# Depthwise convolution of a conformer branch moved from GpSimd to VectorE, as one product and one sum per channel tile

**Trace summary.** The page is one execution under the profiler, slowest core; times in us unless marked ns, Lnnn a source line. Parts: engine busy times, 40 slices in busy tenths (PEclk is TensorE's granted clock), DMA queues, the critical chain, the costliest instruction groups (busy, mean ns, idle before and its releaser), DMA issues.

```text
span 867.1 us, 7928 instructions; the slowest of 8 cores (849.2 to 867.1 us)
## 1 busy us (share of the span) xinstructions
PE 706.7 (82%) x3022; PEld 469.2 (54%) x3022; DVE 614.9 (71%) x403; ACT 523.1 (60%) x449; POOL 401.9 (46%) x262
## 2 busy tenths in 40 slices
PE   6779997991799901989999989797987979879875
PEld 4568874661456601645556556555645656556553
DVE  2434665894489900679989987787967889788776
ACT  3354354762476800576678876776767767767575
POOL 0002893499999987314506442505315045052342
PEclk9899997996899955899999999989999999999997
DMA  8969997995498910599999999999999999999992
GB/s 237 307 218 314 346 318 283 320 344 217 155 322 298 293 49 0 180 327 342 367 302 347 347 347 328 346 342 350 328 348 344 342 333 348 343 344 331 347 332 66
DMA packets 38444, 254.73 MB, mean 294 GB/s; under 512 B 4545, under 2 KB 4867, under 8 KB 8451
## 3 DMA queue, kind: packets, MB, share of 16 engines
q1 hardware_dynamic: 37232, 250.10, 85.1%
q10 hardware_dynamic: 1175, 4.13, 1.7%
HBM read 253.69 MB, written 0.52 MB: 293 GB/s over the span
## 4 chain that ended last, share of the span: by engine, by line
POOL 41%; PE 27%; issue 8%; DVE 8%; ACT 8%; DMA 6%; SPq 2%; ACTq 0%; POOLq 0%; DVEq 0%
POOL conv L639 9%; POOL conv_tap L638 9%; PE bank L1306 8%; PE bank L1307 7%; PE bank L1308 7%; DVE w_low L1031 7%; ACT w_high L742 6%; DMA kv_x<-xt_all_dram 4%; POOL f_sum L701 3%; POOL f_tap L702 3%; POOL f_tap L700 3%; POOL f_sum L699 3%; PE bank L1320 2%; DMA loc_x<-xt_loc_dram 2%; PE bank L1321 2%
## 5 line engine op out<-in xcount | busy, mean ns | idle before, releaser
L1031 DVE TENSOR_TENSOR w_low<-w_raw,w_high 128x2048 fp32r<-128x2048 f32 x223 | 528.8, 2392 | 141.1 <-ACT w_high L742 139.8
L742 ACT ACTIVATE w_high<-w_raw 128x2048 fp32r<-128x2048 f32 x223 | 424.2, 1912 | 182.4 <-PE bank L1308 147.9
L699 POOL TENSOR_TENSOR f_sum<-f_near,par 128x256 f32<-128x256 f32 x11 | 26.6, 2416 | 228.1 <-ACT f_near L950 228.1
L1306 PE MATMUL bank<-w_high,h_high 128*66 128x512 f32 x176 | 74.6, 424 | 33.6 <-DVE w_low L1031 33.5
L1306 PE MATMUL bank<-w_high,loc_high 128*66 128x512 f32 (+1 forms) x224 | 93.0, 415 | 1.1 <-DVE w_low L1031 1.0
L1307 PE MATMUL bank<-w_low,loc_high 128*66 128x512 f32 (+1 forms) x224 | 90.2, 403 | 0.0
L1308 PE MATMUL bank<-w_high,loc_low 128*66 128x512 f32 (+1 forms) x224 | 90.1, 402 | 0.0
L1320 PE MATMUL bank<-w_high,u_pair 128*128 128x512 f32 x176 | 75.4, 428 | 12.0 <-DVE w_low L1031 11.2
L639 POOL TENSOR_TENSOR conv<-conv,conv_tap 128x264 f32<-128x264 f32 x60 | 79.0, 1317 | 4.7
L1320 PE MATMUL bank<-w_high,h_pair 128*128 128x512 f32 x176 | 72.0, 409 | 11.0 <-DVE w_low L1031 10.7
L638 POOL TENSOR_TENSOR conv_tap<-c_near,par 128x264 f32<-128x264 f32 x60 | 74.3, 1239 | 4.6
(11 more groups left out here) (184 smaller groups left out, 1001.5 us busy)
## 6 DMA issues: line engine op xcount, KB each, us to landing
w_raw<-w_up_dram SPq DMA_DIRECT2D x88, 1024.0 KB, 32.5
w_raw<-w_in_dram SPq DMA_DIRECT2D x63, 1024.0 KB, 10.3
w_raw<-w_down_dram SPq DMA_DIRECT2D x40, 1024.0 KB, 32.3
w_raw<-w_out_dram SPq DMA_DIRECT2D x16, 1024.0 KB, 14.2
w_raw<-w_attn_o_dram SPq DMA_DIRECT2D x8, 1024.0 KB, 6.2
w_raw<-w_conv_o_dram SPq DMA_DIRECT2D x8, 1024.0 KB, 12.2
x_tok<-x_all_dram SPq DMA_DIRECT2D x4, 1024.0 KB, 17.0
w_raw<-w_down_dram SPq DMA_DIRECT2D x16, 256.0 KB, 15.7
```

Of the source, the lines that this page charges most:

```text
L699: pool.tensor_tensor(f_sum[:, :, :], f_near[:, :, 1:1 + OWN], tap(1), ALU.mult)
L742: act.activation(high, w_raw[s][:, :], ACT.Copy).then_inc(high_split, 1)
L1031: dve.tensor_tensor(low[:, :], raw[:, :], high, ALU.subtract).then_inc(low_split, 1)
L1306: pe.matmul(ps, high[:, k0 + kk, :], wh, start=start, stop=False)
```

**Starting point.**

| | us |
|---|---|
| median of 3 runs | 869.77 |
| lowest and highest run | 869.27, 881.15 |
| span of the profiled execution, slowest core (core 4) | 867.1 |
| spans of the 8 cores | 849.2 to 867.1 |
| busy on core 4: PE, VectorE, ScalarE, GpSimd | 706.7, 614.9, 523.1, 401.9 |

**Task.**

```
h  = rmsnorm(x);  z = h @ w_in + b_in          # 2048 -> q, k, v, u|ug (2 x 1024), gates (2 x 2048)
a  = attention(q, k, v) @ w_attn_o             # 8 heads over all 512 positions
c  = u * sigmoid(ug)
c  = depthwise_conv(c, conv_dw_w, conv_dw_b)   # 31 taps over the tokens, 1024 channels
c  = silu(layernorm(c)) @ w_conv_o             # layernorm over the channels
x  = x + (sigmoid(g_a) * a + sigmoid(g_c) * c) @ w_out
h2 = rmsnorm(x);  gt, val = split(h2 @ w_ffn_up)
x  = x + (silu(dwconv3(gt)) * val) @ w_ffn_down
y  = rmsnorm(x)
```

**Patch.** The 122 products and additions on GpSimd go away. VectorE does the work for one channel tile at a time with two instructions. The first is a tensor_tensor product of 66 x 31 = 2046 elements: its first input is an access pattern over c_near with step 1 in both dimensions, so that row t is the 31 neighbours of output t, and its second is the tile's 31 weights, repeated for each row. The second is a tensor_reduce that sums each row of 31. They stand behind the splits of i = 17 to 24 (tiles 0 to 3) and i = 34 to 41 (tiles 4 to 7), one instruction behind each split. GpSimd keeps the addition of the bias. The root and rotation of q now stand at the head of GpSimd's list. The buffer of the product, conv_prod (8 KB per partition), takes the place of one slot of the ring, so N_KV goes from 6 to 5 for the whole kernel.

```diff
-N_KV = 6
+N_KV = 5
...
-Q_ROOT_TAP = 12
+CONV_AT = (17, 34)
...
+        conv_prod = at("conv_prod", [MIX, CONV_K], F32, r_kv + 40 * KB)
...
-            def conv_half(b):
-                tiles = slice(half * b, half * b + half)
-
-                def tap_weight(k):
-                    w = col("conv_w", half * b * CONV_K, half * CONV_K).rearrange("p (i k) -> p i k", k=CONV_K)
-                    return w[:, :, k].unsqueeze(2).to_broadcast([P, half, MIX])
-
-                out, tap = conv[:, tiles, :], conv_tap[:, tiles, :]
-                pool.wait_ge(c_stored, 4 * b + 4)
-                step(pool.tensor_tensor(out, c_near[:, tiles, 0:MIX], tap_weight(0), ALU.mult))
-                for k in range(1, CONV_K):
-                    step(pool.tensor_tensor(tap, c_near[:, tiles, k:k + MIX], tap_weight(k), ALU.mult))
-                    step(pool.tensor_tensor(out, out, tap, ALU.add))
-                    if b == 0 and k == Q_ROOT_TAP:
-                        pool.wait_ge(q_ms_ready, 1)
-                        root(q_rstd[0:MIX, :], q_ms[0:MIX, :]).then_inc(q_rstd_ready, 1)
-                        rotate_q()
+            def conv_biased(b):
+                out = conv[:, half * b:half * b + half, :]
+                pool.wait_ge(conv_summed, half * b + half)
                 pool.tensor_tensor(out, out, col("conv_b", half * b, half).unsqueeze(2).to_broadcast([P, half, MIX]),
                                    ALU.add).then_inc(conv_ready, 1)
...
-            conv_half(0)
-            conv_half(1)
+            pool.wait_ge(q_ms_ready, 1)
+            root(q_rstd[0:MIX, :], q_ms[0:MIX, :]).then_inc(q_rstd_ready, 1)
+            rotate_q()
+            conv_biased(0)
+            conv_biased(1)
...
+            def conv_multiply(tile):
+
+                if tile == 0:
+                    dve.wait_ge(chunk_used, GLU_C)
+                if tile % 4 == 0:
+                    dve.wait_ge(c_stored, tile + 4)
+                if tile > 0:
+                    dve.wait_ge(conv_summed, tile)
+                near = c_near[:, tile, :]
+                windows = bass.AP(near.tensor, near.offset, [near.ap[0], [1, MIX], [1, CONV_K]])
+                taps = col("conv_w", CONV_K * tile, CONV_K).unsqueeze(1).to_broadcast([P, MIX, CONV_K])
+                dve.tensor_tensor(conv_prod[:, :, :], windows, taps, ALU.mult).then_inc(conv_multiplied, 1)
+
+            def conv_sum(tile):
+                dve.wait_ge(conv_multiplied, tile + 1)
+                dve.tensor_reduce(conv[:, tile, :], conv_prod[:, :, :], AX.X, ALU.add).then_inc(conv_summed, 1)
+
             for i in range(MIX_C - GLU_C):
                 split(GLU_C + i)
+                for b in range(2):
+                    if CONV_AT[b] <= i < CONV_AT[b] + KC:
+                        tile, part = divmod(i - CONV_AT[b], 2)
+                        (conv_multiply, conv_sum)[part](KC // 2 * b + tile)
```

More of the change, by code:

```diff
@@ L399, in build @@
         c_stored = sem("c_stored")
+        conv_multiplied = sem("conv_multiplied")
+        conv_summed = sem("conv_summed")
         conv_ready = sem("conv_ready")
```

**After the run.** The kernel now needs 3.1% less time.

The changed kernel takes 843.8 us (median of 4 runs) against 869.5, ratio 0.969 with a 95% interval of 0.964 to 0.973: faster by 25.7 us. Forecast were 836.7 us in a range of 827 to 852, so the gain was 33.1 us on paper and 25.7 on the chip, 7.4 us less. The profiled execution has a span of 843.0 us, 24.1 under that of before and 9.0 over the 834.0 of the sum.

What follows compares the result with a forecast made beforehand. GpSimd's list was taken to bound the convolution stage, with transfers stopping because the ring is full. Terms -43.9 - 22.3 + 16.1 + 17.0 = -33.1 us, from 869.8 to 836.7 us; range 827 to 852.

Steps and rivals of the forecast that it cites:

- The wait at the mean: TensorE's 42.0 us wait for GpSimd's last bias addition goes and the mean runs at full clock: gain 43.9 us.
- The work on VectorE: Sixteen instructions of 2.29 us, all on the path: +16.1 us in i = 17 to 24, +17.0 in i = 34 to 41.
- The wait for q: TensorE's 22.3 us wait for rotated q at i = 25 goes, as GpSimd starts root and rotation at once.
- The cover: Margin between q rotated at about 204 us and TensorE's place for it at 209 or later: 5 us.
- Rival A: VectorE reads the product's overlapping rows more slowly, 3.34 us each: 8.4 us more, 845.1 us; chance 0.13.
- Rival C: Rows of 31 break VectorE's stream with a restart per row: slower than before, about 942 at 100 ns; chance 0.03.
- Rival D: The layer norm is held by something else, such as a late second stretch, so nothing is left: 869.8 us; chance 0.03.
- Rival B: TensorE idles in the stretches and its clock falls to 1.2 GHz: 18.4 us more, 855.1 us; chance 0.06.
- the slot: conv_prod takes one ring slot for the whole kernel: cost taken as 0, with 0 to 3 us kept.

Runs made afterwards that it cites:

- late_q: Changed kernel with TensorE's transposes of q behind i = 28 instead of 25 and ScalarE's copies behind i = 30 instead of 28: 834.3 us, ratio 0.961 to before.
- one_tap: Changed kernel with product and sum over 1 tap instead of 31, everything else in place: 833.0 us, ratio 0.953 to the kernel before.
- spread: Changed kernel with the 16 convolution instructions behind every second split instead of each in turn: 838.5 us, ratio 0.967 to the kernel before.
- first_twice: Changed kernel with product and sum of tiles 0 to 3 made twice, 8 more instructions: 861.2 us, ratio 0.984 to the kernel before.
- slot_alone: Kernel before with N_KV 5 instead of 6, one ring slot less and nothing else: 876.9 us, ratio 1.002.

**Why the prediction was right, and where it was off.**

*The wait at the mean.* Right in kind and size. 43.9 us were forecast; from the split of i = 42 to the mean it was 348.15 - 272.1 = 76.1 us before and is 322.63 - 289.49 = 33.1 now, 43.0 less.

*The work on VectorE.* Right in the length of one: 2.28 and 2.27 us measured against 2.29 taken. From i = 17 to i = 25 it took 23.7 us and takes 213.36 - 174.88 = 38.5, so +14.8 against +16.1; from i = 34 to 42 it took 27.2 and takes 42.4, so +15.2 against +17.0. The sums of the stretches were 3 us too large. An instruction in a row costs 2.20 us from start to start (195.11, 197.31, 199.51), not its length, which is 0.7 us less for each eight. In the first stretch the added work also took up three waits of VectorE for chunks, 1.1 us together, while the splits gave back 1.7 and not 2.2; in the second, splits and the steps of attention gave back 2.4 and not 1.3. And GpSimd was not silent in the first stretch, as I had taken it to be: it was at work on q and was the one held up.

*The wait for q.* This is the step that missed: "Root and rotation took 11.4 us in a row", and so the 22.3 us go. q_ms came as forecast, 27.0 us behind the first c_near copy against 28.6. But the 11.4 us were measured where VectorE mostly stood still, and beside a busy VectorE root and rotation take 28.3, 16.9 more. The cover was also larger than the 5 us of the sum: TensorE comes to the transposes at 218.9 us, where q would have been ready at 195.34 + 11.4 = 206.7, so 12.2 us; it is measured at TensorE's place and not at VectorE's split of i = 25. 16.9 against 12.2 leaves the 4.8 us of wait:

```profile
223.66 1.01 PE L1359 MATMUL bank<-ident,q_tok 66*128 66x66 f32 x8 [4.76 <-POOL q_tok L625]
```

From i = 25 to i = 29 it took 35.7 us and takes 17.4, 18.3 less where 22.3 were forecast. late_q shows that the 4.8 us are real: moving the place gives 4.4 back. That my sum also named 16.1 us of VectorE's work as lying on the path here is only in part true. one_tap takes all of that work away and wins 9.7 us, because GpSimd's rotation is the longer leg behind q_ms.

*Why the total came out.* The measured terms are -43.0 - 18.3 + 14.8 + 15.2 = -31.3 us, the segment is 31.7 shorter, and 33.1 were forecast. That this is close is partly luck: an overrun of 16.9 us on GpSimd met a cover 7 us larger than counted, and 3.1 us too many in the stretches stand against the 4.0 missed at q.

I had the reason in hand and used it the wrong way round. The rule of the Trainium skill that I quoted (SBUF — State Buffer, Who interferes with whom) says that the two engines exclude each other, and I asked only what it does to VectorE. The row of the root shows what it does to GpSimd: 66 x 8 elements in 7.96 us against 1.65 before, longer than three of VectorE's instructions. The trace agrees with its part on tensor_reduce: both long rows end as if they ran beside a sum, and the sums kept 2.27 us. That GpSimd was held through three two-input instructions, and not one, I read from starts and ends. In spread it is four, and in first_twice, where the doubled instructions wait for one another, the root gets through at the break between two products and takes 5.8 us. No run moves the sums alone to test it. VectorE lost less: a split took 3.38 us at worst against 2.27.

*Rival A, slow reads of overlapping rows.* Out: 2281 ns for 2046 elements, against 2296 for 2048 with plain rows. The rule of the Trainium skill on pairs that begin at an odd word (Vector Engine (DVE) Microarchitecture Reference, Measured stream behaviour on trn2) makes no cost that shows here; the rows are runs of 31 adjacent words and not pairs, which may be why, though no run tests it. *Rival C*, a restart for each row, is out by the same row. *Rival D* is out: the mean is in time. *Rival B*, the clock at half throughout the stretches, is out: core 4 of the changed kernel has 1.00 in the first and 0.88 in the second. But a level of 0.81 came that I did not have.

```profile
175.00:213.00 38.00, 24.02 (x96) 14.26 (x96) 37.97 (x21) 16.14 (x9) 24.19 (x6) 1.00 0.73 266
247.00:289.00 42.00, 31.44 (x125) 17.80 (x124) 41.38 (x36) 19.83 (x25) 2.60 (x1) 0.88 0.52 187
```

*The front and the rest.* The sum took both as unchanged. On the slowest core the front is 4.6 us longer. In the trace of after, cores 2, 3, 6 and 7 had the granted clock 0.81 and fronts of 162.9 to 168.0 us, the other four 149.3 to 162.3; before, no core had it. Moving the convolution doesn't make that level, as slot_alone shows, and the kernel before has mean clocks like it on the second chip. On the third chip the one traced execution without it is within 1 us of the forecast, and the others have a slowest core with a lower mean clock. That speaks for this level as a large part of the 7.4 us by which the timed gain is short; the executions without a trace can't show it core by core. The rest is 3.0 us longer; the slot accounts for about 2, by single executions and within the 0 to 3 that I kept.

**What to carry to other kernels.**

When work leaves the slower engine, sum what goes from the whole list of that engine, not wait by wait: here two waits of 22 and 42 us belonged to one list of 180 us, and shortening one fed the other. A duration measured while its neighbour stood still is no price for running beside it; look in the trace at what the other engine did in those microseconds. And ask for each added instruction which leg of the path it lies on: of eight in the first stretch, four cost only the 3 us by which they held up GpSimd.

**What the runs showed of the hardware.**

- GpSimd beside a VectorE that issues two-input instructions without a gap: seven instructions in 28.3 us instead of 11.4, a single 66 x 8 one in 7.96 instead of 1.65, and in 10.82 where VectorE's sums came more rarely (spread).
- A product of 2046 float32 elements whose first input is 66 overlapping rows of 31 took 2.28 us, and a sum over rows of 31 took 2.27; 2048 elements in plain long rows took 2.29. In a row they start 2.20 us apart.
- A granted clock of 0.81, neither 1.2 nor 2.4 GHz, on no core to all eight in one execution; where it shows it mostly lasts from some 20 to 190 us, in some traces it is in the segment or late in the kernel. Core 6 and then core 0 of the changed kernel's trace, 60 to 100 us, both with TensorE busy throughout: 148 matmuls on the one, 178 on the other.

```profile
60.00:100.00 40.00, 40.00 (x148) 33.07 (x148) 21.02 (x16) 16.59 (x12) 15.91 (x10) 0.79 0.99 325
```

```profile
60.00:100.00 40.00, 40.00 (x178) 33.15 (x177) 21.00 (x15) 15.09 (x11) 20.50 (x14) 1.00 1.01 328
```
